# A streaming encoder layer: three buffers for the convolution's last rows, and 43 normalised tiles turned by a transposing DMA instead of TensorE

### What is the reference?

```python
def encoder_layer(x, conv_buf, s0, mk, mv, lb, w):
    x = x + 0.5 * swiglu(rms_norm(x, w['ffn1_norm']), w['ffn1_w_gate'], w['ffn1_w_up'], w['ffn1_w_down'])
    z = rms_norm(x, w['mix_norm']) @ w['w_in']
    c_val, c_gate, hq, hf, hi, hg = jnp.split(z, SPLITS, axis=-1)
    y_conv, new_buf = conv_group(c_val, c_gate, conv_buf, ...)   # GLU, depthwise conv of width 31, LayerNorm, swish
    y_hgrn, new_s = hgrn_group(hq, hf, hi, hg, s0, lb, w['hgrn_norm'])   # gated recurrence in chunks of 64, 4 heads
    x = x + jnp.concatenate([y_conv, y_hgrn], axis=-1) @ w['w_out']
    x = x + mem_attend(rms_norm(x, w['xattn_norm']), mk, mv, w['xattn_wq'], w['xattn_wo'])   # 256 memory tokens
    x = x + 0.5 * swiglu(rms_norm(x, w['ffn2_norm']), w['ffn2_w_gate'], w['ffn2_w_up'], w['ffn2_w_down'])
    return x, new_buf, new_s
```

### What was edited?

Two things. `cvo` becomes three buffers, two of them in the space of `hist`; ScalarE no longer waits for a store before the next copy, the stores are issued earlier in SyncE's stream, and the first write over that space (`h_y`) waits for all three. And 43 of the 70 normalised tiles are turned by a transposing DMA that SyncE issues, straight from `xnb` into the operand: the 2 of the memory, 16 of 17 before the convolution, 12 of 17 before attention, and 13 of 17 (0 to 3 and 8 to 16) before the second feed-forward stage. For these `norm_T` and `norm_copy` do nothing, and whoever waited for the copy, or for the buffer, waits for the DMA's semaphore of the buffer's parity. Uses not shown replace `s_xTc` by `norms_done` or by `by_pe` in the same way.

```diff
         hist = [at(85408 + 2048 * i, f"hist{i}", [32, 512], F32) for i in range(2)]
-        cvo = at(89504, "cvo", [30, 512], F32)
+        cvo = [at(89504, "cvo0", [30, 512], F32), hist[0][0:30, :], hist[1][0:30, :]]
...
+        l_nt = [sem("l_nt0"), sem("l_nt1")]
...
+        NDMA = {NBMEM, NBMEM + 1} | {NBMIX + t for t in range(NT) if t != 7}
+        NDMA |= {NBATT + t for t in (0, 1, 4, 5, 8, 9, 10, 12, 13, 14, 15, 16)} | {NBF2 + t for t in (0, 1, 2, 3)}
+        NDMA |= {NBF2 + t for t in range(8, NT)}
+
+        def by_pe(n):
+            return n - len([m for m in NDMA if m < n])
+
+        def by_dma(n, par):
+            return 16 * len([m for m in NDMA if m < n and m % 2 == par])
+
+        def norms_done(w, n):
+            w.wait_ge(s_xTc, by_pe(n))
+            for par in range(2):
+                if by_dma(n, par) > 0:
+                    w.wait_ge(l_nt[par], by_dma(n, par))
+
+        def xnb_free(w, n):
+            if n >= 2:
+                if n - 2 in NDMA:
+                    w.wait_ge(l_nt[n % 2], by_dma(n - 1, n % 2))
+                else:
+                    w.wait_ge(s_xT, by_pe(n - 1))
+
...
+            def norm_turn(n, dst, rows=128):
+                w.wait_ge(s_xn, n + 1)
+                e.dma_start_transpose(out=dst, in_=xnb[n % 2][0:rows, :]).then_inc(l_nt[n % 2], 16)
+
+            def f_turn(p, t):
+                b = [b for b in range(5) if t in FT[b]][0]
+                lo = (t - FT[b][0]) * 128
+                norm_turn((NBF1, NBF2)[p] + t, ffn_mem[p][0][b][:, :, lo:lo + rows_of(t)], rows_of(t))
...
+            for mt in range(2):
+                norm_turn(NBMEM + mt, mnT[:, :, mt * 128:(mt + 1) * 128])
...
+                if b < 2:
+                    w.wait_ge(s_pu, U[26])
+                    for t in (2 * b, 2 * b + 1):
+                        norm_turn(NBMIX + t, xgC[0][:, :, t * 128:(t + 1) * 128])
...
             xg_store(0)
             for b in range(4):
+                w.wait_ge(s_cg, 4 * b)
+                for t in range(4 * b + 4, min(4 * b + 8, NT)):
+                    if t == 16:
+                        norm_turn(NBMIX + t, xgS[:], 64)
+                    elif t != 7:
+                        if b > 0:
+                            w.wait_ge(t_xg[(b + 1) % 2], 16)
+                        norm_turn(NBMIX + t, xgC[(b + 1) % 2][:, :, (t % 4) * 128:(t % 4) * 128 + 128])
                 w.wait_ge(s_cu, 4 * b + 4)
...
+            def cvo_store(k):
+                w.wait_ge(s_cvo, k + 1)
+                e.dma_start(out=(convp_out, convs_out[0], convs_out[1])[k], in_=cvo[k][:]).then_inc(t_cvo, 16)
+
+            cvo_store(0)
             w.wait_ge(s_wog, 4)
-            for t in range(3):
+            for t in range(2):
                 w.wait_ge(t_x1[0], 16)
                 xr_load(t)
+            cvo_store(1)
+            cvo_store(2)
+            xr_load(2)
             w.wait_ge(s_gc, 1)
             w.wait_ge(s_cvu, 20)
             for h in range(4):
                 e.dma_start(out=rstS[:, h * 64:(h + 1) * 64], in_=rst32_d).then_inc(l_rst, 16)
-            for k, dst in enumerate((convp_out, convs_out[0], convs_out[1])):
-                w.wait_ge(s_cvo, k + 1)
-                e.dma_start(out=dst, in_=cvo[:]).then_inc(t_cvo, 16)
...
+                if u == 13:
+                    for t in (0, 1):
+                        norm_turn(NBATT + t, xgA[0][:, :, t * 128:(t + 1) * 128])
...
+            for t in (4, 5):
+                norm_turn(NBATT + t, xgA[1][:, :, (t - 4) * 128:(t - 3) * 128])
...
+            w.wait_ge(s_grp, made("aq", 7))
+            for t in (8, 9, 10):
+                norm_turn(NBATT + t, xgA[0][:, :, (t - 8) * 128:(t - 7) * 128])
+            w.wait_ge(s_grp, made("aq", 15))
+            for t in range(12, 16):
+                norm_turn(NBATT + t, xgA[1][:, :, (t - 12) * 128:(t - 11) * 128])
+            norm_turn(NBATT + 16, xgAS[:], 64)
             gain(NBF2, n_ffn2)
+            w.wait_ge(s_sc, 24)
+            for t in range(4):
+                f_turn(1, t)
+            w.wait_ge(s_sc, 34)
+            w.wait_ge(s_pv, 34)
+            for t in range(8, NT):
+                f_turn(1, t)
...
             def norm_T(n, rows=128):
+                if n in NDMA:
+                    return
                 w.wait_ge(s_idb, 1)
                 w.wait_ge(s_xn, n + 1)
-                w.wait_ge(s_xTc, n)
+                w.wait_ge(s_xTc, by_pe(n))
                 for k in range(KC):
                     mm = e.transpose(out=BF[:, k * 128:k * 128 + rows], in_=xnb[n % 2][0:rows, k * 128:(k + 1) * 128],
                                      identity=idb[0:rows, 0:rows])
                 mm.then_inc(s_xT, 1)
...
             def pairs(b, ccs):
                 n = MN[b]
                 xg = xgC[b % 2] if b < 4 else xgS
-                w.wait_ge(s_xTc, NBMIX + min(NT, 4 * b + 4))
+                norms_done(w, NBMIX + min(NT, 4 * b + 4))
...
-                    if 0 <= a <= 16:
+                    if 0 <= a <= 16 and nn[0] not in NDMA:
                         w.wait_ge(s_PTc, a + 1)
                     norm_T(nn[0], 64 if nn[0] == NBATT + 16 else 128)
...
             def norm_copy(n, dst, rows=128):
-                w.wait_ge(s_xT, n + 1)
+                if n in NDMA:
+                    return
+                w.wait_ge(s_xT, by_pe(n + 1))
                 e.copy(out=dst, in_=BF[:, 0:1024].rearrange("p (k t) -> p k t", k=KC)[:, :, 0:rows]).then_inc(s_xTc, 1)
...
             def cvo_copy(k):
                 w.wait_ge(s_cop, k + 1)
-                w.wait_ge(t_cvo, 16 * k)
                 w.wait_ge(s_hp, 1)
-                e.activation(out=cvo[:], in_=B4[0:30, :], func=AF.Copy, scale=0.5).then_inc(s_cvo, 1)
+                e.activation(out=cvo[k][:], in_=B4[0:30, :], func=AF.Copy, scale=0.5).then_inc(s_cvo, 1)
...
-                w.wait_ge(s_xT, n - 1)
+                xnb_free(w, n)
...
@@ -1912,6 +1987,7 @@
                 w.wait_ge(s_o, u + 1)
                 w.wait_ge(s_rso, 2 * u + 2)
                 w.wait_ge(s_gt, u + 1)
+                w.wait_ge(t_cvo, 48)
```

More of the change, by code:

```diff
@@ L402, in xg_store @@
             def xg_store(b):
-                w.wait_ge(s_xTc, NBMIX + 4 * b + 4)
+                norms_done(w, NBMIX + 4 * b + 4)
                 e.dma_start(out=xnd[b], in_=xgC[b % 2][:]).then_inc(t_xg[b % 2], 16)
@@ L731, in kv_step @@
             def kv_step(s):
-                w.wait_ge(s_xTc, NBMIX)
+                norms_done(w, NBMIX)
                 w.wait_ge(s_kve, s)
@@ L758, in gate_up @@
                     if p == 1 or i >= 2:
-                        w.wait_ge(s_xTc, nb + FT[b][-1] + 1)
+                        norms_done(w, nb + FT[b][-1] + 1)
                     if p == 0 and i == 1:
@@ L825, in halves @@
                     c = 256 * h
-                    w.wait_ge(s_xTc, nb + 4 * i + 2 * h + 2)
+                    norms_done(w, nb + 4 * i + 2 * h + 2)
                     w.wait_ge(l_wga, 16)
@@ L1017, in h_head @@
                 else:
-                    w.wait_ge(s_xTc, NBMIX + NT)
+                    norms_done(w, NBMIX + NT)
                     for hh in range(4):
@@ L1080, in h_yT @@
                 w.wait_ge(s_hTc, u)
-                w.wait_ge(s_xTc, norms)
+                w.wait_ge(s_xTc, by_pe(norms))
                 for h in range(4):
@@ L1106, in attn_q @@
                 w.wait_ge(l_wq, 16)
-                w.wait_ge(s_xTc, NBATT + min(NT, 4 * b + 4))
+                norms_done(w, NBATT + min(NT, 4 * b + 4))
                 for k in range(KC):
```

### What does the profiler show before the change?

One profiled execution on the slowest core, in us unless ns is written; L12 is line 12 of the kernel. 1 busy time (PEld: TensorE's weight loads), 2 busy tenths in 40 slices (PEclk: granted clock), 3 DMA queues, 4 the chain that ended last, 5 costly groups with the idle time before them and its releaser, 6 DMA issues.

```text
span 1597.5 us, 27294 instructions; the slowest of 8 cores (1592.4 to 1597.5 us)
## 1 busy us (share of the span) xinstructions
PE 1500.0 (94%) x9620; PEld 798.7 (50%) x9620; DVE 833.3 (52%) x1337; ACT 541.4 (34%) x1068; POOL 189.4 (12%) x309
## 2 busy tenths in 40 slices
PE   7899999999999999929999989988999999999996
PEld 5554554544544566714444445554454545444543
DVE  1554433454446664717667646674543434544457
ACT  2521111121112443627777556463421111111133
POOL 2311000000000222111111211012210000000012
PEclk9999999999999999969999989999999999999998
DMA  9855033426142687082324440054032110550014
GB/s 193 187 107 89 6 61 73 66 47 101 27 66 106 175 159 188 24 152 84 116 106 159 145 107 1 15 81 73 8 56 38 23 19 1 80 80 1 1 53 166
DMA packets 81878, 129.26 MB, mean 81 GB/s; under 512 B 15675, under 2 KB 53435, under 8 KB 80721
## 3 DMA queue, kind: packets, MB, share of 16 engines
q0 software_dynamic: 47248, 52.58, 22.6%
q1 hardware_dynamic: 34497, 74.93, 13.7%
HBM read 143.84 MB, written 34.00 MB: 111 GB/s over the span
## 4 chain that ended last, share of the span: by engine, by line
PE 82%; DMA 5%; DVE 5%; issue 3%; ACT 2%; POOL 1%; SPq 1%; DVEq 0%; POOLq 0%; ACTq 0%
PE ps_ta L775 9%; PE ps_tb L775 9%; PE ps_td L789 9%; PE ps_tc L789 9%; PE ps_tg L818 6%; PE ps_tf L818 6%; PE ps_te L818 6%; PE ps_tT L727 2%; DMA sb_xres<-x_in 2%; DMA sb_wg_f<-w1g 1%; PE ps_tc L1109 1%; PE ps_ta L1005 1%; PE ps_tc L1219 1%; PE ps_tb L1109 1%; PE ps_tc L1005 1%
## 5 line engine op out<-in xcount | busy, mean ns | idle before, releaser
L1372 ACT ACTIVATE sb_sg_f<-ps_ta 128x512 f32<-128x512 f32 (+2 forms) x110 | 57.5, 523 | 390.6 <-PE ps_ta L775 386.7
L1722 DVE TENSOR_TENSOR sb_hT_f<-sb_sg_f,ps_tc 128x512 bf16<-128x512 f32 (+2 forms) x110 | 65.4, 594 | 226.2 <-PE ps_tc L789 200.5
L1722 DVE TENSOR_TENSOR sb_hT_f<-sb_sg_f,ps_td 128x512 bf16<-128x512 f32 (+2 forms) x110 | 65.3, 594 | 217.1 <-PE ps_td L789 216.0
L775 PE MATMUL ps_ta<-sb_xnT_f,sb_wg_f 128*128 128x512 bf16 (+2 forms) x864 | 171.3, 341 | 2.5 <-ACT sb_xnT_f L1323 1.4
L789 PE MATMUL ps_td<-sb_xnT_f,sb_wu_f 128*128 128x512 bf16 (+2 forms) x864 | 172.4, 343 | 0.0
L789 PE MATMUL ps_tc<-sb_xnT_f,sb_wu_f 128*128 128x512 bf16 (+2 forms) x864 | 171.3, 341 | 0.4 <-DVE sb_hT_f L1722 0.4
L775 PE MATMUL ps_tb<-sb_xnT_f,sb_wg_f 128*128 128x512 bf16 (+2 forms) x864 | 171.3, 341 | 0.0
L1372 ACT ACTIVATE sb_sg_f<-ps_tb 128x512 f32<-128x512 f32 (+2 forms) x110 | 57.4, 522 | 217.5 <-PE ps_tb L775 214.9
L818 PE MATMUL ps_tg<-sb_wd_f,sb_hT_f 128*128 128x512 bf16 x472 | 122.7, 379 | 1.9 <-DVE sb_xres L1763 1.8
L818 PE MATMUL ps_te<-sb_wd_f,sb_hT_f 128*128 128x512 bf16 x468 | 121.8, 379 | 0.9 <-DVE sb_xres L1763 0.6
L818 PE MATMUL ps_tf<-sb_wd_f,sb_hT_f 128*128 128x512 bf16 x468 | 121.9, 379 | 0.8
(11 more groups left out here) (309 smaller groups left out, 2027.7 us busy)
## 6 DMA issues: line engine op xcount, KB each, us to landing
sb_xres<-x1d SPq DMA_DIRECT2D x16, 512.0 KB, 3.3
y_out<-sb_yb SPq DMA_DIRECT2D x16, 512.0 KB, 2.8
x2d<-sb_xres SPq DMA_DIRECT2D x14, 512.0 KB, 2.6
x1d<-sb_xres SPq DMA_DIRECT2D x3, 2048.0 KB, 8.1
sb_xres<-x2d SPq DMA_DIRECT2D x3, 2048.0 KB, 10.1
sb_wd_f<-w1d POOLq DMA_DIRECT2D x5, 1024.0 KB, 10.9
sb_wd_f<-w2d POOLq DMA_DIRECT2D x5, 1024.0 KB, 8.2
sb_xres<-x_in SPq DMA_DIRECT2D x8, 512.0 KB, 12.2
```

The lines of the kernel that those rows point to most:

```text
L775: mm = e.matmul(pg[u % 2][:, 0:n], lhsT=wgs[s][:, k, fi * 128:(fi + 1) * 128], rhs=xnT[b][:, k, :], start=(k == 0), stop=(k == KC - 1))
L1372: e.activation(out=sg[u % 2][:, 0:n], in_=pg[u % 2][:, 0:n], func=AF.Silu).then_inc(s_sg, 1)
L1722: e.tensor_tensor(out=hT[i % 2][:, fi, 0:n], in0=sg[u % 2][:, 0:n], in1=pu[u % 2][:, 0:n], op=ALU.mult).then_inc(s_h, 1)
```

### How fast was the old version?

| | before |
|---|---|
| median of 3 runs | 1599.91 us (1599.81 to 1601.36) |
| the profiled execution's own time | 1599.08 us |
| its span, slowest core (all: 1592.4 to 1597.5 us) | 1597.5 us |
| TensorE busy (PE) | 1500.0 us, 94% |
| VectorE busy (DVE) | 833.3 us, 52% |
| ScalarE busy (ACT) | 541.4 us, 34% |
| GpSimd busy (POOL) | 189.4 us, 12% |
| chain that ended last | PE 82%, DMA 5%, DVE 5%, issue 3%, ACT 2% |

### Did it help?

New time over old: 1.0094, so slower.

The kernel after takes 1616.68 us (median of 4 runs, 1615.99 to 1617.12) against 1600.63 us before (1599.81 to 1601.96): a ratio of 1.0094, 95% interval 1.0082 to 1.0107. It is slower by 0.9%; 1566 us was predicted. The slowest core is now another one (core 7, 1615.6 us), so core 4 is compared with itself from here on: 1597.5 us before, 1612.4 us after.

A forecast was written before the change was run, and what follows sets the result against it. TensorE was taken to bound the kernel, busy 1500.0 of 1597.5 us. Gains of 54 us against 20 us of new waits (15 for buffers, 5 for stores): 1600 - 54 + 20 = 1566 us, range 1546 to 1590.

The forecast's parts named there:

- The stall around the copies of the convolution's last rows goes: Convolution's last-row copies: they no longer wait for each other's stores, so 21.5 + 5.4 + 1.2 = 28 us leave the path.
- The wait foreseen, for the three stores: Start of the recurrence: the first recurrent output must wait for all three stores, 5 us left for it.
- 43 transposed tiles of 0.62 us leave TensorE: Normalised tiles: eight transposes of 0.077 us cost 0.62 us a tile; moving 43 tiles off TensorE saves about 26 us.
- A turn lands in about 5 us, and each of three convolution blocks waits 2 to 4 us for it: Buffer waits: 2 to 4 us per convolution block, about 5 at attention's start, a few in second feed-forward; 15 us.
- The rival that would make the kernel slower: Turns take 10 us or more; some eight four-tile groups each hold TensorE 8 us: 1610 us; slower by over 0.2%, 0.12.
- the full 54 us of gains: Whole kernel: copy stall of 28 us and transposes of about 26 us removed from TensorE, together 54 us.

### Why was the prediction wrong?

The forecast was 1566 us. The main cause of the miss: 12 of the 43 DMA turns, tiles 4 to 16 ahead of and in the convolution, take 11.5 us to land (median, up to 21.9) instead of 3.0 us, because other transfers run there at the same time; with those cut to an eighth the same turns landed in 3.5 us. With only these 12 given back to TensorE the convolution took 135.4 us instead of 182.6 us, and the kernel 1570.7 us beside 1600.2 us for the kernel before; with all 43 it took 1616.68 us beside 1600.63 us.

1. *The stall around the copies of the convolution's last rows goes (28 us, 5 us left for the new wait).* Right in place: from the first copy to the first turn of the recurrence the time fell from 39.5 to 13.6 us. Wrong in what it is worth: with the three buffers alone the kernel gained 15.7 us, since the recurrence grew from 210.4 to 220.9 us. The wait foreseen, for the three stores, did not come; instead TensorE waited 8.6 us for the next turned block, whose load took 22 us beside 4 MB of attention weights. Before, most of these weights had come in during the stall. A stall can hide transfers, and here they came back when it went.

2. *43 transposed tiles of 0.62 us leave TensorE (26 us).* The price was right: TensorE does 24 us less of this work. Outside the convolution the gain is real, but smaller than the work: 31 turns, some 19 us of transposes, gave 13.7 us, as the kernel with these 31 turns (1570.7 us) against the one with the three buffers and no turn (1584.4 us) shows.

3. *A turn lands in about 5 us, and each of three convolution blocks waits 2 to 4 us for it.* This is the step that failed, in its size: that VectorE would wait in order for the buffer was foreseen. Undisturbed, a turn landed in 3.0 us, better than assumed. In the convolution TensorE's waits were 17.7, 11.1, 9.6 and 7.0 us, and about 10 us more were lost because the granted clock of TensorE fell to 0.87 over the stage and its matmuls ran longer. The estimate was taken from the median landing times of two other transfers on SyncE's queue, a 1 MB store (5.3 us) and small rearranging transfers (4.7 us). Both run in this very stretch, between 546 and 609 us in the trace before, so the place was right and the kind was wrong: a small one carries 32 KB and a turn's tile 256 KB, and the store, though larger, moves in packets of 8192 bytes where a turn's have some 250. Which of these makes a turn so slow there, no run shows. The trace before had warnings: one of the four stores took 13.0 us, the DMA engines stood at 8 and 7 tenths in the slices of the convolution, and GpSimd's loads of the recurrence's weights took long to land there:

```profile
sb_xres<-w_in POOLq DMA_DIRECT2D x4, 1024.0 KB, 16.2
```

4. *The rival that would make the kernel slower* (turns of 10 us and more, with two buffers, some eight groups of four tiles that hold TensorE for 8 us each) had the landing time right, but only in the convolution; elsewhere the medians of the stages were 3.0 to 3.9 us. It was given 0.12, and its sum of 1610 us was close to the 1617 us measured, which is in part luck: it spread 64 us of waits over eight groups where 46 us of waits and about 10 us of slower matmuls came in one stage, and it kept the full 54 us of gains where the three buffers and the other 31 turns together gave 29.5. The prediction gave no reason for the low chance; that no transposing DMA was in the trace spoke for a wider range.

What holds the turns up was taken apart by cutting bytes and leaving the turns. With GpSimd's weight loads cut to an eighth, the turns landed in 5.3 us (median) and TensorE's waits fell from 46.0 to 16.2 us. With SyncE's own large transfers cut instead, they landed in 8.4 us and the waits fell to 33.7 us. With both cut, 3.5 us and 8.1 us, a convolution of 139.6 us and a kernel of 1572 us. So the competition with the loads of another engine is the larger part and SyncE's own transfers the smaller one; whether those delay the turns by standing ahead of them in the queue or by taking the same DMA engines is not shown. VectorE's stream passed the delay on: it waited up to 18.8 us for a buffer, and what stood behind it, gating and the reading of sums, kept TensorE's banks.

The Trainium skill, "DMA: Bandwidth & Descriptors", section "Queues, rings and completion order", says that each DMA engine takes turns between the queues that have work, a packet at a time. The landing times fit that: they fell when only the other queue's bytes were cut. A transposing DMA of a tile adds about 1020 packets of some 250 bytes, as the profile counts them, to its queue; no run here changed their size or number, so what part these have in the delay is not shown.

Still open: how the 10 us that the recurrence gives back divide beyond the wait of 8.6 us. On top of the kernel with 31 turns, issuing the attention weights later removed the same wait (6.0 us there) and made another of 4.4 us for the block after, and the recurrence stayed at 214.3 us, beside 215.0. A third buffer for scaled tiles was not tried.

### What carries over to other kernels?

Price work that is moved to a DMA in the stretch where it will run, beside the loads of all queues there, and by transfers of its own kind: the same turn took 3.0 us in attention and 11.5 us in the convolution, where a 1 MB store and transfers of 32 KB had landed in about 5 us. Where there is no such transfer to read, give the range the landing times of the slowest ones there. Where a buffer is released by the transfer, an in-order engine in front of it turns the delay into a stall of all that stands behind; here such work paid in the stages whose DMA engines had time to spare, and was better left on TensorE in the convolution. Before counting a stall as gain, look at which transfers run under it.

### What was not expected of the hardware?

A transposing DMA of a 128x1024 bf16 tile from one on-chip buffer to another landed in 3.0 us and occupied the issuing engine for 1.23 us when the queues were quiet. With queues full its issue alone took up to 8.9 us, which held every later instruction of SyncE. And a stall of 17.7 us on TensorE was followed by a group of eight matmuls at 3.57 us instead of 1.90, at a granted clock of 0.50, and the groups of eight small ones behind the stalls of 11.1 and 9.6 us took 1.01 us instead of 0.61: these waits cost again after their end.
